# Block attention: eight projection pieces in each of slots 4 to 7, value weights loaded in four parts beside short transposes, queries' rotated rows fetched earlier

## The edit

Slots 4 and 5 hold eight pieces in place of ten, and slots 6 and 7 eight in place of six. In slots 4 and 5 the pieces are spread over the first 13 steps, so that steps 13 to 15 have none. The load of the `vg 0` weights, before issued in one go when slot 3's last `mv` piece was done, is issued in four parts, each behind the value product of one of the steps 80, 82, 84 and 86 (slot 5). The load of the `vg 1` weights also waits for the last transpose of the stage. The store and the fetch of rotated rows are split in q (steps 8 and 10) and k (steps 13 and 14). The last three value products stand behind the second and third piece of retention.

```diff
-            4: [(w, 4, j) for w in "qk" for j in range(4)] + [("vg", 0, t) for t in range(2)],
-            5: [(w, 5, j) for w in "qk" for j in range(4)] + [("vg", 0, t) for t in range(2, 4)],
-            6: [("vg", 0, t) for t in range(4, 10)],
-            7: [("vg", 0, t) for t in range(10, 16)]}
+            4: [(w, 4, j) for w in "qk" for j in range(4)],
+            5: [(w, 5, j) for w in "qk" for j in range(4)],
+            6: [("vg", 0, t) for t in range(8)],
+            7: [("vg", 0, t) for t in range(8, 16)]}
...
-    n = 2 * len(M_PIECES[s])
-    return range(n * t // NT, n * (t + 1) // NT)
+    n, steps = 2 * len(M_PIECES[s]), 13 if s in (4, 5) else NT
+    return range(min(n, n * t // steps), min(n, n * (t + 1) // steps))
...
 def pe_ret(pe, k):
     for p, key in enumerate(R_PAIRS[0]):
         pe_r_piece(pe, k, key)
-        if p < 3:
-            pe_values(pe, k, NSTEP - 3 + p)
+        if p == 1:
+            pe_values(pe, k, NSTEP - 3)
+        elif p == 2:
+            pe_values(pe, k, NSTEP - 2)
+            pe_values(pe, k, NSTEP - 1)
...
-    for key in COLS[6:16]:
+    for key in COLS[6:18]:
         pool_col(pool, k, key)
     pool.wait_ge(*k.psum_full.at("mv", 1, 15))
-    pool_big(pool, k, ("vg", 0))
-    for h in range(4):
+    for i in range(4):
+        pool.wait_ge(*k.psum_full.at("m_O", 5 * NT + 2 * i))
+        pool_big(pool, k, ("vg", 0), i, i + 1)
+    for key in COLS[18:20]:
+        pool_col(pool, k, key)
+    pool.wait_ge(*k.psum_full.at("vg", 0, 15))
+    pool.wait_ge(*k.pt_in[(NSTEP - 1) % 4].at(NSTEP - 1))
+    pool_big(pool, k, ("vg", 1))
+    for h in range(1, 4):
...
-    sp_fill(sp, k, 0)
-    sp_head(sp, k, 0)
+    for w in (0, 1):
+        sp_fill(sp, k, 0, w)
+        sp_head(sp, k, 0, (w,))
     for g in range(NSTEP):
         s, t = g // NT, g % NT
-        if t == 13 and s in (0, 1, 2, 4, 5):
-            sp_fill(sp, k, s + 1 if s < 3 else s)
-        if t == 14 and s in (0, 1, 4, 5):
-            sp_head(sp, k, s + 1)
-        if t == 14 and s == 2:
-            sp_head(sp, k, 4)
+        if t in (8, 13) and s in (0, 1, 2, 4, 5):
+            sp_fill(sp, k, s + 1 if s < 3 else s, int(t == 13))
+        if t in (10, 14) and s in (0, 1, 2, 4, 5):
+            sp_head(sp, k, 4 if s == 2 else s + 1, (int(t == 14),))
```

More of the change, by code:

```diff
@@ L1677, in pool_col, with pool_big @@
         *k.wt_in[slot].mark(key))
-def pool_big(pool, k, key):
-    for i in range(4):
+def pool_big(pool, k, key, lo=0, hi=4):
+    for i in range(lo, hi):
         pool.dma_start(out=k.tile["wv"][:, 4 * i:4 * i + 4, :].rearrange("p c n -> p (c n)"),
@@ L1795, in sp_norm, with sp_fill, sp_head @@
         sp.wait_ge(*k.xo_out[i].at("end"))
[L1798 to L1806, removed]
+def sp_fill(sp, k, r, w):
+    sp.wait_ge(*k.act_out.at("qk"[w], r, 3))
+    sp.dma_start(out=k.mfill[w, r // 3, 32 * (r % 3):32 * (r % 3) + 32, :],
+                 in_=k.tile[f"m_{'qk'[w]}{REST_SLOT[r] % 3}"][96:128, :]).then_inc(*k.fill_out.mark(r, w))
+def sp_head(sp, k, s, ws=(0, 1)):
     h = SLOT_HEAD[s]
     if h >= 6:
-        sp.wait_ge(*k.fill_out.at(3 * (h - 6) + 2))
+        sp.wait_ge(*k.fill_out.at(3 * (h - 6) + 2, 1))
         sp.wait_ge(*k.psum_full.at("m_S", 16 * (s - 3) + 15, 3))
     else:
-        sp.wait_ge(*k.fill_out.at(h))
-    for w in (0, 1):
+        sp.wait_ge(*k.fill_out.at(h, ws[-1]))
+    for w in ws:
         tile = k.tile[f"m_{'qk'[w]}{s % 3}"]
```

## The program it belongs to

```python
h = rmsnorm(x, attn_norm_w)                       # x: 8 x 2048 x 2048
rq, rk, rv, rg, mq, mk, mv, g_ret, g_moba = split(h @ w_in)
o_ret  = silu(rg) * headnorm(retention(rotary(rq), rotary(rk), rv))   # 4 heads of 256, chunks of 128
o_moba = moba_attention(rotary32(mq), rotary32(mk), mv)               # 8 heads of 128
# moba: each query sees its own block of 256 keys (causal) and the 3 best past blocks,
#       the best by q . mean(keys of the block); one softmax over all of them
merged = sigmoid(g_ret) * (o_ret @ w_ret_up) + sigmoid(g_moba) * (o_moba @ w_moba_up)
x = x + merged @ w_out
up = causal_dwconv(rmsnorm(x, ffn_norm_w) @ w_ffn_up);  a, b = split(up)
out = rmsnorm(x + (silu(a) * b) @ w_ffn_down, final_norm_w)
```

## Baseline

| what | value |
|---|---|
| time, median of 3 runs | 3872.07 us (3870.15 to 3875.64) |
| the profiled execution's own time | 3871.7 us |
| its span, slowest of 8 cores | 3870.7 us |
| cores' spans | 3842.2 to 3870.7 us |
| TensorE matmul busy | 3598.6 us, 93% |
| VectorE busy | 1786.6 us, 46% |
| ScalarE busy | 1161.2 us, 30% |
| TensorE waiting for `m_pt<-m_p` | 37.0 us in 9 waits, longest 14.7 |
| TensorE waiting for `m_k<-scr_mrot` | 13.9 us in 4 waits, longest 8.4 |

### Profiler output for the unedited kernel

One profiled execution on the slowest core, in us unless ns is written; L12 is line 12 of the kernel. 1 busy time (PEld: TensorE's weight loads), 2 busy tenths in 40 slices (PEclk: granted clock), 3 DMA queues, 4 the chain that ended last, 5 costly groups with the idle time before them and its releaser, 6 DMA issues.

```text
span 3870.7 us, 54076 instructions; the slowest of 8 cores (3842.2 to 3870.7 us)
## 1 busy us (share of the span) xinstructions
PE 3598.6 (93%) x17984; PEld 1690.5 (44%) x17984; DVE 1786.6 (46%) x3545; ACT 1161.2 (30%) x2025; POOL 157.7 (4%) x302
## 2 busy tenths in 40 slices
PE   4689988799996999999699999999999997999998
PEld 2335544344442444444244444444444443444444
DVE  2326767434562121111133677777777783111222
ACT  4325655123223111111023444444444441000111
POOL 0000000000000000000000000000000010010000
PEclk9899999999997999999899999999999999999999
DMA  6247777523326333222654233333333368868442
GB/s 178 81 90 126 125 123 134 91 42 47 56 42 109 68 67 68 51 56 47 143 192 175 57 66 66 66 66 66 76 78 66 66 110 164 234 174 203 157 153 89
DMA packets 417577, 393.67 MB, mean 102 GB/s; under 512 B 345376, under 2 KB 361888, under 8 KB 402208
## 3 DMA queue, kind: packets, MB, share of 16 engines
q1 hardware_dynamic: 374400, 252.84, 25.1%
q0 software_dynamic: 42912, 137.38, 21.3%
HBM read 385.44 MB, written 93.85 MB: 124 GB/s over the span
## 4 chain that ended last, share of the span: by engine, by line
PE 83%; DMA 8%; DVE 4%; issue 2%; SPq 1%; ACT 1%; DVEq 0%; ACTq 0%; POOLq 0%
PE ps L761 26%; PE ps L360 26%; PE ps L884 15%; PE ps L368 6%; PE ps L712 5%; DMA p_xt<-x 2%; DMA m_pt<-m_p 2%; DVE m_s L1317 1%; DMA o_mgt<-scr_mg 1%; PE ps L524 1%; PE ps L491 1%; DMA fring<-w_upt 1%; DMA scr_gt<-f_g 1%; SPq L1922 1%; DMA g_orA<-scr_or 0%
## 5 line engine op out<-in xcount | busy, mean ns | idle before, releaser
L360 PE MATMUL ps<-hT,wt 128*128 128x512 bf16 x3712 | 846.1, 383 | 4.8 <-DVE r_rt L1214 2.6
L884 PE MATMUL ps<-d_wd,d_gtt 128*128 128x512 bf16 x2816 | 610.5, 380 | 6.7 <-DVE e_xr L1651 6.7
L360 PEld LDWEIGHTS ps<-hT,wt 128*128 128x128 bf16 x3712 | 362.2, 99 | 424.6 <-issue 18.1
L884 PEld LDWEIGHTS ps<-d_wd,d_gtt 128*128 128x128 bf16 x2816 | 276.1, 98 | 341.0 <-issue 10.2
L368 PE MATMUL ps<-wv,hT 128*128 128x512 bf16 x1536 | 365.3, 390 | 0.0
L761 PE MATMUL ps<-h,fring 128*128 128x512 f16 x1376 | 327.5, 381 | 13.0 <-DMA fring<-w_upt 11.6
L761 PE MATMUL ps<-h,f_t 128*128 128x512 f16 x1376 | 326.8, 380 | 1.0 <-ACT f_u L1103 1.0
L1472 DVE TENSOR_TENSOR g_sg<-ps,g_sg 128x512 f32<-128x512 f32 x128 | 82.5, 686 | 511.8 <-PE ps L360 510.5
L761 PE MATMUL ps<-h_s,f_t 128*128 128x512 f16 x1376 | 311.0, 379 | 0.4 <-DVE h L1512 0.4
L1651 DVE TENSOR_TENSOR e_xr<-ps,e_xr 128x512 f32<-128x512 f32 x128 | 87.9, 690 | 444.0 <-PE ps L884 402.1
L712 PE MATMUL ps<-o_wout,o_mgt 128*128 128x512 bf16 x1024 | 227.9, 384 | 35.0 <-DMA o_mgt<-scr_mg 35.0
(11 more groups left out here) (147 smaller groups left out, 3556.5 us busy)
## 6 DMA issues: line engine op xcount, KB each, us to landing
fring<-w_upt POOLq DMA_DIRECT2D x98, 512.0 KB, 7.3
wt<-w_cols POOLq DMA_DIRECT2D x71, 512.0 KB, 7.2
e_xr<-scr_x SPq DMA_DIRECT2D x32, 1024.0 KB, 6.9
scr_gt<-f_g SPq DMA_DIRECT2D x88, 256.0 KB, 2.6
d_gtt<-scr_gt SPq DMA_DIRECT2D x32, 704.0 KB, 8.6
p_xt<-x SPq DMA_DIRECT2D x16, 1024.0 KB, 9.8
o_xb<-x SPq DMA_DIRECT2D x16, 1024.0 KB, 6.6
scr_x<-o_xb SPq DMA_DIRECT2D x16, 1024.0 KB, 4.7
```

Of the source, the lines that this page charges most:

```text
L360: mm = pe.matmul(k.ps[bank][:, :], wt[:, w0 + kc, :], acts[:, kc, j * 512:(j + 1) * 512], start=(kc == 0), stop=(kc == last))
L884: mm = pe.matmul(k.ps[DOWN_BANKS[n % 8]][:, :], gt[:, kc * 128:(kc + 1) * 128], T[f"d_wd{w}"][:, kc, :], start=(kc == 0), stop=(kc == NH - 1))
```

## Measured

The kernel needs nearly the same time, 0.38% less.

The changed kernel took 3860.64 us (median), the kernel before in the same comparison 3874.19 us; the ratio is 0.9962 with a 95% interval of 0.9946 to 0.9978: 13.6 us faster by the medians, 8.5 to 21 us by the interval. The forecast was 3845 us with a range that ended at 3859, and -27 us: the sign came true, about half of the gain did not.

A forecast was written before the change was run, and what follows sets the result against it. TensorE bounds attention steps with pieces, elsewhere the chain of VectorE, exponential and transpose. Terms -10, -12, -4, -3, +2 and 0 give -27 us, so 3845 us, range 3831 to 3859; chance 0.93 of over 0.2% faster.

The forecast's parts named there:

- The stall at the end of slot 3 goes: At 478 us, where a transpose crosses a load of value weights, TensorE's 10.9 us idle shrinks to about 1: -10 us.
- some clock: The 17.4 us of matmuls in both stretches, at clocks 0.75 and 0.72, take 12.7 at full clock; -4 us counted.
- The hole behind slot 7 goes: TensorE idles 14.7 us there; the first transpose must still land (3.4 us), partly under two pieces: -12 us.
- The early q rows: q rows fetched early shorten the `m_k<-scr_mrot` waits, 13.9 us in all; the longest, before slot 0, mostly stays: -3 us.
- The pieces' new balance: Slots 6 and 7 gain +2 to +3 us each, slots 4 and 5 give back 1 to 2 each: together +2 us.
- The four parts of the weights beside short transposes should fit into the four buffers of `m_pt`: 0.: The load's four parts beside short transposes were claimed to cost 0 us.
- The other side that was named: Slots 4 and 5: uncovered k-row fetch, uncovered long transposes, load parts stalling slot 5; some 10 us each, 3880 us; slower 0.02.
- The bare steps with the late fetch of k rows: Last steps of slots 4 and 5, without pieces, leave the in-order k-row fetch uncovered: some 10 us.
- the three transposes whose median of 14.3 us the forecast quotes: The last three transposes beside the load took 14.3 us, where those of slots 6 and 7 took 3.4.

## Review

### Why the prediction was only half right

Main cause of the measured outcome. The kernel before lost time at two places where a 2 MB load of weights crossed DMA transposes on the critical path. The change takes the second load off the transposes altogether, which is worth 9.7 us: with the wait for the last transpose alone, put into the kernel before, the interval from slot 7's block means to retention went from 124.8 to 115.1 us and the time to 0.9975 of the kernel before. It moves the first from the end of slot 3 into slot 5, where it still crosses transposes and costs as much: slot 4 went from 65.0 to 52.3 us, slot 5 from 52.9 to 65.9. With the load left out, slot 5 took 53.7 us; with it back in its old place slot 4 took 64.3 us and slot 5 54.2. So 12 us were won and lost again, and the kernel gained 13.6 us instead of 27.

Point by point:

- **The stall at the end of slot 3 goes: -10 us, and some clock.** Right. Slot 4 became 12.7 us shorter, and 12.0 of them came back when the load alone was put back.
- **The hole behind slot 7 goes: -12 us, and some clock.** Short of the sum, and its make-up was not foreseen. The interval shrank by 10.5 us. It would have shrunk by 124.8 - 108.0 = 16.8 us, but the second load now runs beside the table of sines that the next rotation needs (9.5 us to land beside it, 4.5 ahead of it), and TensorE waits 4.3 to 6.0 us for that rotation on every core. With the sines ahead of the load the interval was 108.0 us.
- **The early q rows: -3 us.** Right as far as the slots tell, though no run has this part alone: slots 0 and 1 are 2.0 and 2.3 us shorter, slots 2 and 3 1.3 and 0.3 us longer, slot 0 begins 0.5 us earlier, -3.2 in all.
- **The pieces' new balance: +2 us.** Right in sign and about in size: slot 6 is 2.3 us longer with two pieces more. Slots 4 and 5 gave back less than the 1 to 2 us each for their two pieces less: with the load in its old place slot 4 took 64.3 us, 0.7 less than before; without any load slot 5 took 53.7 us, 0.8 more than before, with three steps bare of pieces and 6.0 us idle where it had 1.9.
- **"The four parts of the weights beside short transposes should fit into the four buffers of `m_pt`: 0."** This is the step that failed. It measured +12.2 us. The step set the delay of single transposes against the buffers, and neither the work that the 16 DMA engines had to do in the slot nor how far a transpose gets while a load runs.

The engines' work could have been added up from the kernel before. Its slot 5 had a DMA share of 0.77 over 54 us, 41.6 us of all 16 engines, and the packets of such a load took 42.4% of 35 us behind slot 7, 14.8 us, and 55.1% of 22 us at the end of slot 3, 12.1 us. The estimate from these, 53.7 to 56.4 us, fills or exceeds the slot. The changed kernel shows the same: over the whole of slot 5 the GpSimd queue's loads took 33.1% of 66 us, 21.8 us; without the load, 13.3% of 54 us, 7.2 us. The load is thus 14.6 us, beside 0.74 x 54 = 40 us of other work in a slot that took 53.7 us without it. Such a sum is a guide and not a proof: packet times hold some waiting and can overlap (the share behind slot 7 before was 1.04), and beside the table of sines the second load, of the same size, took only 34.1% of 35 us, 11.9 us. Cutting a load in parts does nothing to it. Nor did moving two weight columns four steps on within the slot, which left it at 65.8 us (cores 4 to 7). Two parts in each of two slots cost 3.9 and 4.6 us, 30% less in all, with both slots at a DMA share of 0.81 to 0.84.

How a load holds a transpose up can be read from the packets. At the end of slot 3 in the kernel before, the four parts were issued from 476.20 to 477.75 us and the transpose at 478.63. Packets, MB and share of 16 engines of the GpSimd queue (q0, the load) and the SyncE queue (q1, the transposes) from 484 to 491 us:

```profile
q0 software_dynamic: 322, 1.19, 95.1%
q1 hardware_dynamic: 324, 0.08, 8.6%
```

and from 492 to 494 us, when the load was all but through:

```profile
q1 hardware_dynamic: 1615, 0.40, 101.8%
q0 software_dynamic: 7, 0.01, 2.2%
```

From 484 to 491 us, with both queues at work, they sent packets in equal numbers. But a packet of the load holds about 3.7 KB and one of the transposes about 0.25 KB, so the transposes went at 46 packets per us, and at 808 once the load was gone. The transpose landed at 494.36 us, 1.6 us behind the last part of the load (492.72). The one behind slot 7, issued 0.3 us ahead of the load, landed 0.7 us behind the whole of it (717.44 against 716.73). In slot 5 of the changed kernel the transpose of 7.20 us landed 0.8 us behind the part beside it, and the one of 12.23 us landed 3.2 us behind the last part and 0.7 us behind the weight column issued after it. So beside a load in flight a transpose went only as fast as its small packets got their turns, in one burst as in parts. The Trainium skill, page "DMA: Bandwidth & Descriptors", section "Queues, rings and completion order", states that each engine serves the queue rows it has work for in turn, packet by packet. The trace agrees: 322 packets of one queue went beside 324 of the other. No run changed the size of the packets or the order of the queues, so that this is what makes the 12 us is read from the traces and not tested; that the load makes them is shown by the runs without it and with it moved.

TensorE's clock made the rest of slot 5's loss. Of the 12.2 us, 9.1 are idle time and about 3 slower matmuls. The granted clock of the slot was 0.89, a mix of stretches at 2.4 and at 1.2 GHz; it was 0.92 without the load. It was 1.00 from 545 to 565 us and 0.84 from 565 to 577, where TensorE was busy for only 4.06 of 12 us. In the first 15 us of the slot it was 0.81, behind a wait of 2.4 us for the k rows.

The other side that was named had three stalls at 10 us each. The one from the parts of the load in slot 5 came, with 12 us; the forecast had put 0 for it into the sum. The bare steps with the late fetch of k rows cost much less: without the load, slot 5 idled 4.1 us more than before in all. And of the three transposes whose median of 14.3 us the forecast quotes, only two crossed the load (22.5 and 14.3 us); the first had landed in 4.1 us.

### What to carry to other kernels

When a load is moved out of a stall, price it where it lands: take its share of the DMA engines times its duration, add the share that the new stretch already has, and compare with the stretch's length. Here cutting the load in parts and spare buffers did not hide an excess of engine work; sharing it between two slots hid 30% of it. Look in the packet rows for who gets through while the load runs: a transfer of many small packets falls behind one of large packets. And see what else is in flight in the new place that the next stage waits for, as the table of sines was here.

### What the runs showed of the hardware

- While a load in packets of about 3.7 KB and transposes in packets of about 0.25 KB shared the engines, the packets went in equal numbers, 322 against 324 in 7 us, and the transposes at 46 packets per us instead of 808. The transpose in flight beside a 2 MB burst landed 1.6 us behind the burst's last part at the end of slot 3 and 0.7 us behind it at the end of slot 7, there though it had been issued 0.3 us ahead of the burst.
- A 2 MB load beside 2-byte DMA transposes cost this kernel the same 12 us in one burst at the end of slot 3 (a single transpose of 15.0 us from issue to landing) and in four parts issued over 20 us in slot 5 (transposes of 5.4, 7.2 and 12.2 us): the burst was no worse.
- The cost grew faster than the bytes, with the parts at other steps of the slot: 3.9 to 4.6 us for 1 MB in a slot, 12.2 us for 2 MB.
- A mean DMA share of 0.80 over a slot hid stretches of 0.86 to 1.05 behind one of 0.40, and TensorE waited in them: the share needn't come near 1.00 over a whole slot for DMA to hold the chain up.
